# Two RMS norms in a row: both means from one pass over the unscaled x, and x scaled after the second norm

## The diff under test

ScalarE squares each unscaled tile twice, the second time with `scale=final_norm`, and VectorE adds both up, in `sq_sum` and in `gained_sum`. TensorE takes both means in one group. The second norm's mean is worked out per token: the mean of the gained squares times the square of the first factor. Both factors are formed from these columns, and TensorE spreads the second one first. VectorE writes `h2_full` from the unscaled x with the product of both gains and both factors, then `lo`, and only then scales x in place. The store of x is issued by ScalarE inside the loop that evacuates `sbqk`, at its third turn.

```diff
 (TensorE)
-        mean_of_squares("final", SEG_X)
-        mean_of_squares("pre_mix", SEG_X)
+        pe.wait_ge(*summed["final", KD - 1])
+        pe.wait_ge(*summed["gained", KD - 1])
+        for b in range(NBLK):
+            T.matmul(dst[:, b:b + 1], sq_sum[:, b * P:(b + 1) * P], mean_ones[:, 0:1], start=True, stop=True)
+            ins = T.matmul(dst[:, NBLK + b:NBLK + b + 1], gained_sum[:, b * P:(b + 1) * P], mean_ones[:, 0:1],
+                           start=True, stop=True)
+        for what, at in (("pre_mix", NBLK), ("final", 0)):
+            dst = take(("spread", what))
+            pe.wait_ge(*inverted[what])
+            for b in range(NBLK):
+                ins = T.matmul(dst[:, b * P:(b + 1) * P], rcol[:, at + b:at + b + 1].broadcast_to([P, P]), ident,
+                               start=True, stop=True)
 (ScalarE)
+            if what == "final":          # in square(), ahead of the plain square
+                if k >= 3:
+                    act.wait_ge(*summed["gained", k - 2])
+                S.activation(scratch[3 + k % 2][:, 0:TX] if k else gained_sum, src, ACT.Square,
+                             scale=param("final_norm", k)).then_inc(*squared.tick(("gained", k)))
-        root("final", TX)
-        for k in range(KD):
-            act.wait_ge(*normed["final", k])
-            square("pre_mix", k, xall[:, k, 0:TX], TX)
-        S.dma_start(dram["x_spill"].rearrange("k p t -> p k t"), xall[:, :, 0:TX]
-                    ).then_inc(*x_stored.tick("all", by=16))
+        S.activation(rms[:, 0:NBLK], ps(("norm", "final"))[:, 0:NBLK], ACT.Sqrt, bias=param("eps")
+        act.wait_ge(*combined["second_mean"])
+        S.activation(rms[:, NBLK:2 * NBLK], first_squared, ACT.Sqrt, bias=param("eps")).then_inc(*rooted.tick("pre_mix"))
         for m in range(8):
             casts("sbqk", m)
+            if m == 2:
+                act.wait_ge(*normed["final", KD - 1])
+                S.dma_start(dram["x_spill"].rearrange("k p t -> p k t"), xall[:, :, 0:TX]
+                            ).then_inc(*x_stored.tick("all", by=16))
 (VectorE)
+            if what == "final":          # in sum_square(), behind the plain sum
+                V.tensor_tensor(gained_sum, gained_sum, scratch[3 + k % 2][:, 0:TX], ALU.add
+                                ).then_inc(*summed.tick(("gained", k)))
-        factor = invert("final", TX)
-        for k in range(KD):
-            V.scalar_tensor_tensor(xall[:, k, 0:TX], xall[:, k, 0:TX], param("final_norm", k), factor[:, 0:TX],
-            if k:
-                sum_square("pre_mix", k - 1, TX)
-        plain_norm("pre_mix", lambda k: xall[:, k, 0:TX], "pre_mix")
+        V.reciprocal(first, rms[:, 0:NBLK]).then_inc(*inverted.tick("final"))
+        V.tensor_tensor(first_squared, first, first, ALU.mult)
+        V.tensor_tensor(first_squared, first_squared, ps(("norm", "final"))[:, NBLK:2 * NBLK], ALU.mult
+        V.reciprocal(second, rms[:, NBLK:2 * NBLK]).then_inc(*inverted.tick("second"))
+        V.tensor_tensor(second, second, first, ALU.mult).then_inc(*inverted.tick("pre_mix"))
+        for k in range(KD):
+            V.scalar_tensor_tensor(h2_full[:, k, :], xall[:, k, 0:TX], both_gains[:, k:k + 1], ps(("spread", "pre_mix")),
+        for k in range(KD):
+            V.tensor_tensor(h2_lo[:, k, :], h2_full[:, k, :], f32(h2_hi[:, k, :]), ALU.subtract
+        for k in range(KD):
+            V.scalar_tensor_tensor(xall[:, k, 0:TX], xall[:, k, 0:TX], param("final_norm", k), ps(("spread", "final")),
```

More of the change, by code:

```diff
@@ L527, in decay_before @@
         return divmod(n, 4) if n >= 0 else None
+    gained_sum = rstd[:, 0:TX]
+    both_gains, first_squared = ssm_small[:, 0:KD], ssm_small[:, KD:KD + TX // P]
     y_sum = [rstd[:, 0:512], sq_sum[:, 0:512]]
@@ L531, in build @@
     cb_masked = mod_row
-    NORMS = ("mix0", "ffn0", "mix1", "ffn1", "final", "pre_mix", "post_mix", "pre_ffn", "post_ffn")
+    NORMS = ("mix0", "ffn0", "mix1", "ffn1", "final", "post_mix", "pre_ffn", "post_ffn")
     def tensor_program():
@@ L821, in tensor_program @@
         ffn("up", "down", 1, acts_of("ffn1", h_hi, h_lo), SEG_X, "g1", g_of[1])
-        mean_of_squares("final", SEG_X)
-        mean_of_squares("pre_mix", SEG_X)
+        dst = take(("norm", "final"))
+        pe.wait_ge(*summed["final", KD - 1])
[4 more added lines that the diff above has]
+                           start=True, stop=True)
+        ins.then_inc(*mean_made.tick("final"))
+        for what, at in (("pre_mix", NBLK), ("final", 0)):
[4 more added lines that the diff above has]
+                               start=True, stop=True)
+            ins.then_inc(*spread.tick(what))
         h2 = acts_of("pre_mix", h2_hi, h2_lo)
@@ L1212, in round_plain @@
         def round_plain(what):
-            root(what, TX)
+            if what != "pre_mix":
+                root(what, TX)
             for k in range(KD):
@@ L1447, in scalar_program @@
                      product_done["o", KD - 1], after_down1)
-        root("final", TX)
-        for k in range(KD):
-            act.wait_ge(*normed["final", k])
-            square("pre_mix", k, xall[:, k, 0:TX], TX)
-        S.dma_start(dram["x_spill"].rearrange("k p t -> p k t"), xall[:, :, 0:TX]
-                    ).then_inc(*x_stored.tick("all", by=16))
+        act.wait_ge(*mean_made["final"])
+        S.activation(rms[:, 0:NBLK], ps(("norm", "final"))[:, 0:NBLK], ACT.Sqrt, bias=param("eps")
+                     ).then_inc(*rooted.tick("final"))
+        act.wait_ge(*combined["second_mean"])
+        S.activation(rms[:, NBLK:2 * NBLK], first_squared, ACT.Sqrt, bias=param("eps")).then_inc(*rooted.tick("pre_mix"))
         act.wait_ge(*product_done["up", 87])
@@ L1811, in sum_square @@
                             ).then_inc(*summed.tick((what, k)))
+            if what == "final":
+                dve.wait_ge(*squared["gained", k])
+                dve.wait_ge(*(summed["gained", k - 1] if k > 1 else squared["gained", 0]))
+                V.tensor_tensor(gained_sum, gained_sum, scratch[3 + k % 2][:, 0:TX], ALU.add
+                                ).then_inc(*summed.tick(("gained", k)))
         def invert(what, width):
@@ L2119, in vector_program @@
                      lambda part: add_gated("down", 1, part, 1, 5, SEG_X, "final" if part == 2 else None))
-        factor = invert("final", TX)
-        for k in range(KD):
-            V.scalar_tensor_tensor(xall[:, k, 0:TX], xall[:, k, 0:TX], param("final_norm", k), factor[:, 0:TX],
+        V.tensor_tensor(both_gains, param("final_norm", 0, KD), param("pre_mix", 0, KD), ALU.mult
+                        ).then_inc(*combined.tick("both_gains"))
+        sum_square("final", KD - 1, TX)
+        first, second = rcol[:, 0:NBLK], rcol[:, NBLK:2 * NBLK]
+        dve.wait_ge(*rooted["final"])
+        V.reciprocal(first, rms[:, 0:NBLK]).then_inc(*inverted.tick("final"))
+        dve.wait_ge(*inverted["final"])
+        V.tensor_tensor(first_squared, first, first, ALU.mult).then_inc(*combined.tick("first_squared"))
+        dve.wait_ge(*combined["first_squared"])
+        V.tensor_tensor(first_squared, first_squared, ps(("norm", "final"))[:, NBLK:2 * NBLK], ALU.mult
+                        ).then_inc(*combined.tick("second_mean", bank=("norm", "final")))
+        dve.wait_ge(*rooted["pre_mix"])
+        V.reciprocal(second, rms[:, NBLK:2 * NBLK]).then_inc(*inverted.tick("second"))
+        dve.wait_ge(*inverted["second"])
+        V.tensor_tensor(second, second, first, ALU.mult).then_inc(*inverted.tick("pre_mix"))
+        dve.wait_ge(*combined["both_gains"])
+        dve.wait_ge(*spread["pre_mix"])
+        for k in range(KD):
+            V.scalar_tensor_tensor(h2_full[:, k, :], xall[:, k, 0:TX], both_gains[:, k:k + 1], ps(("spread", "pre_mix")),
+                                   ALU.mult, ALU.mult
+                                   ).then_inc(*normed.tick(("pre_mix", k),
+                                                           bank=("spread", "pre_mix") if k == KD - 1 else None))
+        for k in range(KD):
+            dve.wait_ge(*hi_made["pre_mix", k])
+            V.tensor_tensor(h2_lo[:, k, :], h2_full[:, k, :], f32(h2_hi[:, k, :]), ALU.subtract
+                            ).then_inc(*lo_made.tick(("pre_mix", k)))
+        dve.wait_ge(*spread["final"])
+        for k in range(KD):
+            V.scalar_tensor_tensor(xall[:, k, 0:TX], xall[:, k, 0:TX], param("final_norm", k), ps(("spread", "final")),
                                    ALU.mult, ALU.mult
```

## What the kernel has to compute

```python
def rms_norm(x, w):
    y = x * lax.rsqrt(jnp.mean(x * x, axis=-1, keepdims=True) + 1e-6)
    return y * w

x = rms_norm(x, final_norm)            # end of the first block
...
h = rms_norm(x, pre_mix_norm_2)        # start of the second block
proj = h @ w_in                        # the first columns made are "sbqk"
...
x = x + rms_norm(mixed @ w_out, post_mix_norm_2)
```

## The kernel as it stood

| | |
|---|---|
| median of 3 executions | 2919.35 us (2916.37 to 2921.5) |
| profiled execution | 2922.78 us, span 2921.3 us |
| TensorE matmul busy | 2716.5 us, 93% of the span |
| VectorE busy | 1145.3 us, 39% |
| ScalarE busy | 1000.2 us, 34% |
| chain that ended last | TensorE 86%, VectorE 8%, ScalarE 3% |

### Profiler output for the unedited kernel

How to read it: one execution, slowest core, us unless ns; L and a number is a source line. 1 busy time by engine, 2 the same in 40 slices (tenths; PEclk the granted TensorE clock), 3 DMA queues, 4 the chain that set the end, 5 groups by cost and what they waited for, 6 DMA issues and landing times.

```text
span 2921.3 us, 34263 instructions
## 1 busy us (share of the span) xinstructions
PE 2716.5 (93%) x14164; PEld 2170.4 (74%) x14164; DVE 1145.3 (39%) x1919; ACT 1000.2 (34%) x1527; POOL 834.7 (29%) x359
## 2 busy tenths in 40 slices
PE   5996999999999988899999799999889999799996
PEld 4884878888888865578888677787757888588885
DVE  4785243223223346534232414525664111531323
ACT  3112233213212326534242326632454223433322
POOL 1220222222222220044444342231102444244442
PEclk9997999999999998999999899998889999899998
DMA  6323223223211210022223221122101223122321
GB/s 241 110 87 118 99 101 130 101 98 133 101 58 51 73 65 1 8 79 87 101 87 100 83 99 58 53 90 73 44 1 40 97 91 130 51 101 87 101 86 66
DMA packets 72282, 247.08 MB, mean 85 GB/s; under 512 B 8128, under 2 KB 8640, under 8 KB 72128
## 3 DMA queue, kind: packets, MB, share of 16 engines
q1 hardware_dynamic: 54464, 189.98, 19.1%
q10 hardware_dynamic: 17664, 54.92, 5.4%
HBM read 240.67 MB, written 4.19 MB: 84 GB/s over the span
## 4 chain that ended last, share of the span: by engine, by line
PE 86%; DVE 8%; ACT 3%; issue 1%; DMA 1%; DVEq 0%; ACTq 0%
PE psum L568 22%; PE psum L570 22%; PE psum L569 22%; PE psum L647 2%; PE psum L598 1%; PE psum L600 1%; PE psum L599 1%; PE psum L764 1%; PE psum L784 1%; PE psum L611 1%; PE psum L774 1%; PE psum L617 1%; PE psum L612 1%; DVE sq_sum L1810 1%; PE psum L859 1%
## 5 line engine op out<-in xcount | busy, mean ns | idle before, releaser
L2533 POOL TENSOR_TENSOR w_lo<-w_raw,w_hi 128x1024 fp32r<-128x1024 f32 (+2 forms) x355 | 834.5, 2354 | 2053.5 <-ACT w_hi L1182 2053.4
L568 PE MATMUL psum<-h_hi,w_hi 128*128 128x512 f32 (+1 forms) x2128 | 796.7, 374 | 8.1 <-DVE psum L1966 8.1
L570 PE MATMUL psum<-h_hi,w_lo 128*128 128x512 f32 (+1 forms) x2128 | 786.1, 369 | 0.0
L569 PE MATMUL psum<-h_lo,w_hi 128*128 128x512 f32 (+1 forms) x2128 | 785.9, 369 | 0.0
L1884 DVE SCALAR_TENSOR_TENSOR scratch<-psum,params,scratch 128x511 f32<-128x511 f32 (+3 forms) x416 | 277.2, 686 | 578.4 <-ACT scratch L1255 534.8
L1182 ACT CAST w_hi<-w_raw 128x1024 fp32r<-128x1024 f32 (+2 forms) x355 | 358.2, 1010 | 367.4 <-PE psum L570 275.6
L568 PEld LDWEIGHTS psum<-h_hi,w_hi 128*128 128x128 f32 x2128 | 400.2, 188 | 97.8 <-issue 12.6
L569 PEld LDWEIGHTS psum<-h_lo,w_hi 128*128 128x128 f32 x2128 | 400.3, 188 | 76.4 <-issue 1.9
L570 PEld LDWEIGHTS psum<-h_hi,w_lo 128*128 128x128 f32 x2128 | 399.9, 188 | 75.6
L568 PE MATMUL psum<-g_hi,w_hi 128*128 128x512 f32 (+1 forms) x704 | 259.4, 369 | 6.6 <-DVE g_lo L1908 6.6
L570 PE MATMUL psum<-g_hi,w_lo 128*128 128x512 f32 (+1 forms) x704 | 259.0, 368 | 0.0
(11 more groups left out here) (351 smaller groups left out, 3238.2 us busy)
## 6 DMA issues: line engine op xcount, KB each, us to landing
w_raw<-in_up SPq DMA_DIRECT2D x132, 512.0 KB, 3.2
mod_ring<-in_mod ACTq DMA_DIRECT2D x80, 512.0 KB, 4.2
w_raw<-in_down SPq DMA_DIRECT2D x48, 512.0 KB, 3.2
w_raw<-in_gate SPq DMA_DIRECT2D x24, 512.0 KB, 3.2
w_raw<-in_in_ab SPq DMA_DIRECT2D x20, 512.0 KB, 3.2
w_raw<-in_down_end SPq DMA_DIRECT2D x24, 384.0 KB, 3.1
mod_first<-in_mod SPq DMA_DIRECT2D x16, 512.0 KB, 15.2
w_raw<-in_xbc SPq DMA_DIRECT2D x16, 512.0 KB, 3.2
```

Source lines behind the costliest of these rows:

```text
L568: T.matmul(to, hi[:, k, :], a_hi, start=k == 0, stop=False)
L569: T.matmul(to, hi[:, k, :], a_lo, start=False, stop=False)
L570: ins = T.matmul(to, lo[:, k, :], a_hi, start=False, stop=k == kt - 1)
L2533: G.tensor_tensor(w_lo[q][:, 0:size], raw[i % NRAW][:, 0:size], f32(w_hi[q][:, 0:size]), ALU.subtract).then_inc(*weight_lo.tick(i))
```

## Expected

TensorE sets the end, except between the first block's last product and the pair sbqk, where it waits for two norms in series. There 9.8 us replace 20.2, so 10.4 us go: 2909.0 us, range 2904.5 to 2914.0.

## On the chip

| | before | changed |
|---|---|---|
| median (7 executions each) | 2921.5 us | 2911.68 us |
| lowest to highest | 2915.71 to 2928.14 us | 2905.37 to 2914.06 us |
| profiled span | 2921.3 us | 2908.3 us |

What follows compares the result with a forecast made beforehand.

Steps and rivals of the forecast that it cites:

- the 14.6 us from the first norm's first multiplication to the second's: Between the two norms: eight scalings with squares and sums, a mean, root, reciprocal and spread leave the path, 14.6 us.
- the sixteen rows of means: On the path ahead of the second norm: sixteen means instead of eight on TensorE, some 2.6 us.
- Two squares and two sums: On the path at the last tile: squared twice and added up twice, 2 x 0.64 + 2 x 0.70 = 2.7 us.
- the roots, reciprocals and small multiplications: After the means: two roots at 0.27 us, two reciprocals at most 0.35 us each, three small multiplications at 0.2 us each.
- the spread: Ahead of the second norm's first multiplication: one spread stays on the path, 2.06 us.
- the handovers: Between the added steps on the path: a few tenths of a us, within the 9.8 us in all.
- The pair goes on as before: At the pair sbqk: paced by the same multiplications and roundings, only about 10.4 us earlier.
- The second spread: Off the path: it falls into TensorE's wait for the first rounded tile; no size given.
- the 10.4 us forecast: From the last tile's square to the second norm's first multiplication: 9.8 us in place of 20.2, so 10.4 us go.
- The clock as a rival: Follow-up theory, not in the prediction: earlier granted clock makes the gain; B 29 us or less, time 7 us lower; no chance given.
- The way to the other side: Store of x meets sbqk's streaming weights; a weight waits at most 12.4 us, time 2921.4 us; given little, no number.
- The gain stays: Behind the pair: what follows is bound by TensorE, so the gain should stay.

## Afterwards

### Why the prediction was right, and where a term was off

The main cause of the measured 10.8 us: the second norm's own pass left the path between the last product of the first block and the first product of the second, the pair `sbqk`. From VectorE's last gated addition to x, its last step of the first block, to the second norm's first multiplication it took 20.94 us before and 11.14 us with the change; up to the end of the pair `sbqk` it is 10.46 us less (25.40 us in place of 35.86).

**What is removed.** The prediction took out the 14.6 us from the first norm's first multiplication to the second's. The runs bear it out part by part. With the scaling of x put back ahead of the second norm alone, the distance to the first multiplication rose from 11.14 to 15.29 us, and 5.0 us of the gain on the whole were left. With all gained squares and their sums made behind the last product, it rose to 15.64 us. So the scalings, put back, cost 4.15 us and the squares, made late, 4.50 us, and neither alone is the gain. The second norm's mean, root, reciprocal and spread took 4.57 us of the 14.6 in the kernel before (1678.55 to 1683.12); no run put them back alone.

**What is added.** Here a term was mis-sized. The prediction gave some 2.6 us to the sixteen rows of means, twice the 1.32 us of eight before. They took 3.55 us. The two sums end later (3.65 us after the last gated addition, against 2.15 us with the second sum left out). TensorE had stood idle for 3.83 us when the means began, in place of 2.33 us before, and by then the granted clock had fallen to 0.50, the lower level of 1.2 GHz: each pair of rows took 0.43 us. Busy time and granted clock (next to last but one) of that stretch:

```profile
1667.00:1671.00 4.00, 2.99 (x15) 2.90 (x14) 0.50 (x3) 0.34 (x2) 0.00 (x0) 0.50 0.02 4
```

With the second sum left out the eight rows began 2.3 us after the last gated addition and took 1.13 us. The other terms held better. Two squares and two sums were put at 2.7 us and took 2.87 us (1663.44 to 1666.31); the roots, reciprocals and small multiplications were put at 1.84 us and took 1.61 us (1670.03 to 1671.64); the spread was put at 2.06 us and took 2.1 us. For the handovers the sum left 0.6 us, and they took 0.2 us. In all, 10.36 us (1663.44 to 1673.80) stand where 9.8 us were forecast.

With the price that the run without the second sum gives, the sum closes: 14.61 us removed, as the trace before has them, less 3.93 us that the second sum with its means costs, less 1.03 us for the added columns (1.38 us in place of 0.35 from the first root to the spread), gives 9.65 us; 9.80 us were measured up to the first multiplication.

**The pair goes on as before.** The prediction had the pair start earlier and take as long, paced by the same multiplications and roundings. The second spread did fall into the wait for the first rounded tile, as forecast: the pair began 1.54 us behind the first multiplication, and 1.55 us before. But it took 0.66 us less from the first multiplication to its end (14.26 us against 14.92). Before, its first 4.2 us ran at the lower clock, behind an idle time of 1.58 us; with the change TensorE was busy with both spreads right up to the pair, the clock was back at 2.4 GHz by 1677 us, and VectorE's multiplications, one each 0.66 us, then set its pace. This made up for the dear means, so the 10.4 us forecast and the 10.46 us measured agree by two deviations that cancel, which is luck.

**The clock as a rival.** Keeping TensorE busy through the norms of the kernel before raised the granted clock of the stretch from 0.67 to 0.90 and shortened it by 2.67 us only, with no change of the whole time that could be measured. In that kernel the clock fell again ahead of the pair, and holding it up there too would give about 1 us more, by an estimate from its own rows. So the clock cannot make the 10.46 us; the shorter path does.

**The store of x.** The way to the other side that was named, a weight held up by the store that now comes while they stream, came about in part. Transfers of the store and of the last two weights of `sbqk`, before and then after (count, KB each, median us from issue to landing):

```profile
x_spill<-xall ACTq DMA_DIRECT2D x1, 2048.0 KB, 7.4
w_raw<-in_sbqk SPq DMA_DIRECT2D x2, 512.0 KB, 3.9
```

```profile
x_spill<-xall ACTq DMA_DIRECT2D x1, 2048.0 KB, 9.9
w_raw<-in_sbqk SPq DMA_DIRECT2D x2, 512.0 KB, 8.1
```

The two weights landed some 4 us later after their issue than before, and the store took 2.5 us more. But TensorE did not wait for them, which fits the reason that the prediction gave, that weights are loaded ahead. The 12.4 us that it took as the most for the store belong to the later read of x from DRAM; the store itself took 7.4 us before. In the 52 us from the end of the pair TensorE was busy for all 52.00 us in both kernels, while the DMA rate rose from 102 to 149 GB/s.

**The gain stays.** Behind the pair nothing took it back: ScalarE's first copy of `sb_v` moved from 1754.13 to 1744.17 us, and the profiled span shrank by 13.0 us. The 3 us beyond the 10 are 3.11 us at a higher granted clock in one stretch that the change does not touch. In the profiles of six kernels with the same matmuls behind the pair, that part took between 1218.0 and 1226.7 us, and TensorE's busy time in it moved with it, from 1139.97 to 1149.63 us; so those 3 us are not credited to the change.

### What to carry to other kernels

Where two norms follow each other with only a gain between them, the second's mean can be had from the first's unscaled input, and then the whole pass between them leaves the path; count what leaves by the serial chain, here 14.6 us, and not by the busy time of the engines, which hardly moved. Then price what is added at the level of the clock that holds there: behind the longer wait the means cost 0.22 us a row, and 0.14 us a row where the second sum was left out. When a change is worth a few us in a time that scatters by 5 us either way, compare distances between the same two instructions in the traces, and check the rest of the span for busy time that moved by itself.

### What the hardware showed

**A sum that met GpSimd's.** With the change, VectorE's sum of squares for the last tile but one took 1.09 us, where the same operation takes 0.68 us. The timeline of GpSimd, before and then after:

```profile
1660.41 2.38 POOL L2533 TENSOR_TENSOR w_lo<-w_raw,w_hi 128x1024 fp32r<-128x1024 f32 x1 [1.80 <-ACT w_hi L1182]
```

```profile
1661.50 2.37 POOL L2586 TENSOR_TENSOR w_lo<-w_raw,w_hi 128x1024 fp32r<-128x1024 f32 x1 [1.79 <-ACT w_hi L1198]
```

After, GpSimd's operation ends at 1663.87 us, 0.54 us into the sum that began at 1663.33; before, it ended at 1662.79, ahead of the sum at 1662.84. It came later because the gained square goes ahead of the weight's rounding on ScalarE, which GpSimd waits for. The page "SBUF — State Buffer" of the Trainium skill, section "Who interferes with whom", says that a VectorE instruction with two inputs in SBUF contends with a GpSimd instruction that reads SBUF. The trace agrees: the sum, with both inputs in SBUF, took 0.41 us more. The sum one tile earlier, begun 0.59 us ahead of the end of GpSimd's operation, took 1.14 us, and the plain sums that met no operation of GpSimd took 0.68 us. The 1.09 us stand in the chain that ended last: VectorE began the last tile's sum 0.34 us after its plain square was there (1664.68 to 1665.02).

**A square with a scale per partition takes longer.** ScalarE's timeline after, the gained square and the plain one of the last tile:

```profile
1663.44 0.72 ACT L1205 ACTIVATE scratch<-xall,params 128x512 f32<-128x512 f32 x1 [2.02 <-DVE xall L1951]
1664.07 0.61 ACT L1214 ACTIVATE scratch<-xall 128x512 f32<-128x512 f32 x1
```

The prediction took 0.64 us for each. The second began 0.09 us ahead of the first one's end, so the two together took 1.24 us (1663.44 to 1664.68) and cost no more than forecast. The page "ScalarE: Activation LUTs" of the Trainium skill, section "What ACT_TABLE_LOAD costs", gives about 93 ns for each operand that is a pointer to one value per partition; the trace agrees, with 0.11 us between the two.
